# Identity matmuls ahead of TensorE's waits, and an earlier load of the mask's plane

**Trace summary.** How to read it: one execution, slowest core, us unless ns; L and a number is a source line. 1 busy time by engine, 2 the same in 40 slices (tenths; PEclk the granted TensorE clock), 3 DMA queues, 4 the chain that set the end, 5 groups by cost and what they waited for, 6 DMA issues and landing times. The chain is left out here.

```text
span 1402.9 us, 24764 instructions; the slowest of 8 cores (1387.9 to 1402.9 us)
## 1 busy us (share of the span) xinstructions
PE 1299.0 (93%) x8983; PEld 1206.3 (86%) x8983; DVE 1051.4 (75%) x1907; ACT 597.4 (43%) x1230; POOL 407.7 (29%) x539
## 2 busy tenths in 40 slices
PE   3799999999999999999999978999796988889996
PEld 3799999999999999999997958999576887889996
DVE  6877877777777777777757458999745775688976
ACT  6522233333333322233344245676543424466654
POOL 5711111111221111111112003667215866213320
PEclk9999999999999999999999999999999998999999
DMA  5111111111111111111101054222005212268864
GB/s 168 61 46 46 53 47 46 54 53 58 56 46 46 46 46 46 53 46 48 54 29 66 6 155 124 63 90 91 23 20 192 66 44 65 65 214 254 269 220 122
DMA packets 61849, 115.69 MB, mean 82 GB/s; under 512 B 20105, under 2 KB 26249, under 8 KB 61474
## 3 DMA queue, kind: packets, MB, share of 16 engines
q1 hardware_dynamic: 60002, 109.99, 25.3%
q10 hardware_dynamic: 1584, 2.95, 0.5%
q0 software_dynamic: 144, 1.18, 0.2%
HBM read 108.63 MB, written 5.46 MB: 81 GB/s over the span
## 5 line engine op out<-in xcount | busy, mean ns | idle before, releaser
L1185 PE MATMUL ffn_bank<-ffn_planes_b,ffn_wc 128*128 128x264 f32 x1848 | 251.3, 285 | 2.4 <-POOL ffn_planes_b L857 2.4
L1185 PEld LDWEIGHTS ffn_bank<-ffn_planes_b,ffn_wc 128*128 128x128 f32 x1848 | 236.2, 189 | 2.6 <-issue 2.6
L231 PE MATMUL ffn_bank<-o_d,o_a 128*128 128x512 f32 x960 | 226.7, 395 | 2.8 <-DVE o_d L956 2.8
L231 PEld LDWEIGHTS ffn_bank<-o_d,o_a 128*128 128x128 f32 x960 | 180.1, 189 | 43.2 <-DVE o_d L956 3.0
L847 POOL TENSOR_TENSOR ffn_s<-ffn_quarter 128x512 f32<-128x512 f32 x22 | 28.4, 1289 | 547.6 <-DMA ffn_quarter<-in_ffn_up 544.1
L1185 PE MATMUL ffn_bank<-ffn_planes_a,ffn_wc 128*128 128x256 f32 x1320 | 175.7, 283 | 0.9 <-POOL ffn_wc L851 0.5
L1002 DVE SCALAR_TENSOR_TENSOR o_x<-ffn_bank,o_x 128x512 f32<-128x512 f32 x280 | 172.9, 679 | 0.0
L1185 PEld LDWEIGHTS ffn_bank<-ffn_planes_a,ffn_wc 128*128 128x128 f32 x1320 | 165.9, 190 | 1.5 <-POOL ffn_wc L851 0.7
L688 ACT COPY ffn_part<-ffn_bank 128x256 f32<-128x256 f32 (+1 forms) x132 | 49.6, 375 | 262.3 <-PE ffn_bank L1185 259.3
L951 DVE TENSOR_TENSOR ffn_wc<-ffn_quarter,ffn_wc 128x512 fp32r<-128x512 f32 x129 | 101.9, 791 | 78.4 <-ACT ffn_wc L665 78.1
L665 ACT CAST ffn_wc<-ffn_quarter 128x512 fp32r<-128x512 f32 x132 | 82.0, 621 | 53.4 <-PE ffn_bank L1185 51.1
(11 more groups left out here) (469 smaller groups left out, 2802.2 us busy)
## 6 DMA issues: line engine op xcount, KB each, us to landing
ea_raw<-in_w_last SPq DMA_DIRECT2D x60, 512.0 KB, 4.9
qk_w_mix<-in_w_mix SPq DMA_DIRECT2D x30, 512.0 KB, 4.2
ffn_quarter<-in_ffn_up SPq DMA_DIRECT2D x44, 256.0 KB, 2.7
ffn_quarter<-in_ffn_gate SPq DMA_DIRECT2D x44, 256.0 KB, 2.8
xT<-in_ffn_down SPq DMA_DIRECT2D x22, 512.0 KB, 4.1
mf_raw_d<-in_ffn_down SPq DMA_DIRECT2D x44, 256.0 KB, 5.5
o_x<-in_x SPq DMA_DIRECT2D x7, 512.0 KB, 11.0
ea_raw<-in_w_mix SPq DMA_DIRECT2D x7, 512.0 KB, 6.0
```

The lines of the kernel that those rows point to most:

```text
L231: mm = nc.tensor.matmul(out, stationary(k)[a], moving(k)[b], start=(start and at == 0 and i == 0), stop=(stop and 3 * at + i == n - 1))
L1185: mm = nc.tensor.matmul(out, wc[:, ring(n, c), low, k], b[:, k], start=(fresh and k == 0 and i == 0), stop=(k == KD // 2 - 1 and i == 2), ...
```

**Old kernel.**

| | before |
|---|---|
| median of 3 runs | 1403.9 us (1401.79 to 1421.4) |
| the profiled execution | 1404.73 us |
| its span, slowest of 8 cores | 1402.9 us (1387.9 to 1402.9) |
| TensorE matmul busy | 1299.0 us (93%) |
| VectorE busy | 1051.4 us (75%) |
| ScalarE busy | 597.4 us (43%) |
| GpSimd busy | 407.7 us (29%) |
| mean granted TensorE clock, slowest core | 0.971 |

**Computes.**

```python
x = x + 0.5 * swiglu(rms_norm(x, ffn1_norm), ffn1_w_gate, ffn1_w_up, ffn1_w_down)
h = rms_norm(x, mix_norm)
(qa, ka, va, qi, ki, wi, qb, kb, vb, zb, bb, ab, gate_a, gate_b) = split_columns(h @ w_in)
oa = dsa(qa, qi, wi, ka, va, ki)       # indexer scores, top 256 keys (68 for a sample), softmax over them
ob = gated_deltanet(qb, kb, vb, zb, bb, ab, ...)  # causal conv, silu, chunked delta rule, gated norm
merged = sigmoid(gate_a) * (oa @ w_branch_a) + sigmoid(gate_b) * (ob @ w_branch_b)
x = x + merged @ w_out
x = x + 0.5 * swiglu(rms_norm(x, ffn2_norm), ffn2_w_gate, ffn2_w_up, ffn2_w_down)
y = rms_norm(x, final_norm)            # also returned: new k, v, indexer k, conv and delta states
```

**Change tried.** A helper multiplies the identity by itself into PSUM that is free at that point. It is called 3 to 9 matmuls at a time, in every stage, ahead of waits of TensorE or at the end of a stage. The plane's load goes to another buffer, waits for less, and its add comes ahead of the last gates.

```diff
@@ -221,6 +221,12 @@
 
     def __init__(self, ident, rest):
         self.ident, self.rest = ident, rest
+
+
+def keep_busy(nc, out, ident, n):
+
+    for _ in range(n):
+        nc.tensor.matmul(out, ident, ident, start=True, stop=True)
 
 
 def three_passes(nc, out, stationary, moving, ks, start=True, stop=True):
@@ -1135,6 +1141,9 @@
                 pe.wait_ge(h_ready, i + 1)
                 for k_half in range(2):
                     if p == SAMPLES:
+                        if k_half == 0:
+                            free_of(0, False, False)
+                            keep_busy(nc, quadrant(0, 0, 0)[:, 0, :], ident[:], 5)
                         pe.wait_ge(formed, formed_by(("lo22", 0), ("T2", 0), ("T3", 0)))
                         out = bank[3][:, 0:D // 8].rearrange("p (a k t) -> p a k t", a=2, t=SEQ_S)[:, k_half]
                     else:
@@ -1148,6 +1157,12 @@
 
             def product(n, c, r):
                 out = bank[{C_A11: Y, C_A12: W, C_S2: Y, C_S1: Z, C_S3: Y, C_S4: Z, C_A22: Y}[c][r]][:, 0:RAN[r]]
+                if n == 0 and c == C_A11 and r == 0:
+                    free_of(0, False, False)
+                    keep_busy(nc, out[:, 0:P], ident[:], 5)
+                if n == 0 and c == C_S2 and r == 1:
+                    free_of(4, True, False)
+                    keep_busy(nc, bank[DOWN[0]][:, 0:P], ident[:], 5)
                 wait_w_low(pe, n, c)
                 if n == 0:
                     name = ("lo11", "lo21", "T2", "T1", "T3", "lo22", "T4")[c]
@@ -1187,6 +1202,9 @@
                 mm.then_inc(multiplied, 1)
 
             def down_proj(n):
+                if n == 0:
+                    free_of(4, True, False)
+                    keep_busy(nc, bank[DOWN[0]][:, 0:P], ident[:], 5)
                 pe.wait_ge(dn_lo, n + 1)
                 for m in range(NO):
                     t, columns = DOWN_ORDER[m // 2], slice(m % 2 * 512, m % 2 * 512 + 512)
@@ -1244,6 +1262,8 @@
                     product(n, c, r)
                 if n < DOWNS:
                     down_proj(n)
+            pe.wait_ge(added, NO * DOWNS)
+            keep_busy(nc, bank[DOWN[0]][:, 0:P], ident[:], 5)
 
 
 def project_small(nc, x, ident, down, gain, hT, w_small, va, keys, small, xT, out_d, stored, const, const_in):
@@ -1356,6 +1376,8 @@
                     mm = nc.tensor.transpose(norm.pT[(2 * NT + i) % 4][:, b, 0:r], x.tile(t, slice((k + b) * P, (k + b + 1) * P)),
                                              ident[0:r, 0:r])
                 mm.then_inc(x_turned, 1)
+            pe.wait_ge(copied, NT)
+            keep_busy(nc, bank[0][:, 0:P], ident[:], 3)
 
 
 def project_own(nc, const, hT, weights, q8, qi, keys, kT, kiT, plane, plane_in):
@@ -1481,6 +1503,7 @@
                 turn(i)
             for n in range(NB):
                 if n == 0:
+                    keep_busy(nc, p_out[0][:, 0, 0:P], const.ident[:], 9)
                     pe.wait_ge(first_lo, 1)
                     side_by_side(nc, p_out[0][:, :, 0:NOWN], lambda k: (w_hi[:, 0, k, :], w_lo[:, 0, k, :]),
                                  lambda k: hT[:, :, k, own], range(KD // 2), range(KD))
@@ -1586,6 +1609,7 @@
                     pe.wait_ge(cleared, 1)
                     nc.tensor.matmul(p_logit[u % 4][0:SEQ_S, 0:n], qi[:, h // 2, P:NOWN], keysT[:, h % 2, :],
                                      start=True, stop=True).then_inc(logits, 1)
+            keep_busy(nc, p_keys[:, 0, :], const.ident[:], 5)
 
 
 
@@ -1637,7 +1661,7 @@
         own_joined, q_first = s.sem("own_joined"), s.sem("q_first")
         JOINED = LAST - 2
         old_part = padded[:, PAD:]
-        plane = padded[:, 0:SEQ]
+        plane = square[:, 0:SEQ]
         plane_kept = s.sem("plane_kept")
         block = s.block()
 
@@ -1684,8 +1708,7 @@
                 wait_split(sp, n - RAW)
                 weights.load(sp, Q_BLOCKS + n)
                 if n == len(order) - 1:
-                    sp.wait_ge(conv_done, ADDS * NKV)
-                    sp.wait_ge(tailed, NKV)
+                    sp.wait_ge(conv_done, ADDS * (NKV - 1))
                     sp.dma_start(plane, plane_in).then_inc(plane_kept, 16)
 
         @block.scalar
@@ -1923,12 +1946,12 @@
             for j in range(JOINED, NOWN_BLOCKS - 2):
                 split(j + 2)
             nc.vector.tensor_scalar(own, own, TAKEN, UNSELECTED, ALU.not_equal, ALU.mult)
+            dve.drain()
             convolve_last()
+            dve.wait_ge(plane_kept, 16)
+            nc.vector.tensor_tensor(own, own, plane, ALU.add)
             for j in range(JOINED, NOWN_BLOCKS):
                 join_own(j)
-            dve.drain()
-            dve.wait_ge(plane_kept, 16)
-            nc.vector.tensor_tensor(own, own, plane, ALU.add)
 
         @block.tensor
         def _(pe):
@@ -1951,6 +1974,7 @@
                                         lambda k: (hT_hi[:, k, a:b], hT_lo[:, k, a:b]), ks, ks[0] == 0, ks[-1] == KD - 1)
 
                 if i == 0:
+                    keep_busy(nc, p_kv[0][:, 0:P], const.ident[:], 4)
                     pe.wait_ge(first_lo, 1)
                     part(0, range(KD // 2))
                 wait_split(pe, n)
@@ -2000,6 +2024,8 @@
                     sum_squares(i - 1)
             for j in range(LAST, NOWN_BLOCKS):
                 project_own_block(j)
+            pe.wait_ge(small_ready, 2)
+            keep_busy(nc, p_small[:, 0:P], const.ident[:], 5)
 
 
 def attend(nc, const, decays, small, a_log, dt_bias, q8, kT, va, scores, cache_k, cache_v, aT, sums, inv_norm, tail, new_conv,
@@ -2133,9 +2159,12 @@
             for j in range(4):
                 mm = nc.tensor.transpose(p_oT[:, j, :], o_tok[:, j * P:(j + 1) * P], const.ident[:])
             mm.then_inc(o_turned, 1)
+            pe.wait_ge(topped, HEADS)
+            keep_busy(nc, p_s[(HEADS - 1) % 2][:, 0:P], const.ident[:], 3)
             pe.wait_ge(normed, U)
             pe.wait_ge(oT_ready, 1)
             nc.tensor.transpose(p_oT[0:HD, 0, :], o_s[:], const.ident[:]).then_inc(o_turned, 1)
+            keep_busy(nc, p_s[(HEADS - 1) % 2][:, 0:P], const.ident[:], 3)
 
         @block.vector
         def _(dve):
@@ -2594,6 +2623,8 @@
                 if at:
                     pe.wait_ge(y_kept[p], joined[n] + at)
                 else:
+                    if p == 0 and n in (0, NTP - 1):
+                        keep_busy(nc, p_z[0][:, 0, :], ident, 9 if n == 0 else 4)
                     pe.wait_ge(y_spread, n + 1)
                 for h in range(H2):
                     mm = nc.tensor.matmul(p_z[p][:, h, :], low[:, n % KEPT, H2 * p + h, :], Y[:, n % 2, H2 * p + h, :], start=True,
@@ -2601,6 +2632,10 @@
                 mm.then_inc(z_done[p], 1)
 
             def y_level(n, at, p):
+                if n == NTP - 2 and at == 0 and p == 0:
+                    pe.wait_ge(y_kept[0], joined[n])
+                    pe.wait_ge(x_kept[0], squared[n])
+                    keep_busy(nc, p_yx[0][:, 0, :], ident, 4)
                 pe.wait_ge(z_kept[p], joined[n] + at + 1)
                 if at:
                     pe.wait_ge(x_kept[p], squared[n] + at)
@@ -2772,6 +2807,7 @@
             for h in range(HB):
                 mm = nc.tensor.matmul(p_yx[0][:, h, :], kdec[:, NTP % FADED, h, :], V_of[:, h, :], start=True, stop=True)
             mm.then_inc(ss_done, 1)
+            keep_busy(nc, front_0[:, 0, :], ident, 7)
 
         @block.vector
         def _(dve):
@@ -3485,6 +3521,8 @@
             def down(b):
                 half, n = halves[b]
                 wait_d_low(pe, b)
+                if b == 0:
+                    keep_busy(nc, p_down[0][:, 0:P], const.ident[:], 3)
                 pe.wait_ge(prod_low, n + 1)
                 if b == NF - 1:
                     pe.wait_ge(up_reduced, NF)
@@ -3494,6 +3532,7 @@
                     if d == KH - 1 or b == 2 * NF - 1:
                         mm.then_inc(d_used, 1)
 
+            keep_busy(nc, p_b[0][:, 0:P], const.ident[:], 4)
             pe.wait_ge(ab_low, 2)
             for n in range(KD):
                 wait_low(pe, SLOTS + n // 2)
```

**Estimate beforehand.** The prediction took TensorE to be full for most of the span, with the change acting only at stage joints and first steps of chains. It summed 1403.9 - 11 (clock) - 2 (plane) = 1391 us, range 1382 to 1401.

**Effect.** The edit saved 0.62% of the run time.

The kernel after the change takes 1393.2 us (median of 20 runs) against 1403.7 us before (20 runs); the ratio is 0.9938, 95% interval 0.9919 to 0.9957. The profiled execution took 1392.3 us, and its slowest core 1390.5 us.

The account below looks back on a forecast made before the run.

Parts of the forecast that it names:

- The step that TensorE finds its clock at half where it has waited: At joints between stages and first steps of chains: after waits TensorE runs 4 us stretches at granted clock 0.50.
- The step that all falls avoided would give about 20 us, of which 11 were counted: About eleven half-clock stretches on covered waits, 2 to 5 us of work each: all avoided about 20 us, 11 counted.
- The step that little would come from stages that VectorE sets: Several stretches lie in stages VectorE sets (start of first feed-forward part, merge), one reason for counting 11 us, not 20.
- The step that the plane's wait of 2.3 us goes: End of the selection: with the plane loaded earlier, the 2.3 us wait goes and the add stays, giving about 2 us.
- The step that the matmuls cost little: At the covered waits: the few small matmuls stand inside TensorE's idle time, so they should cost little.
- the way to a slower kernel: Fillers don't hold the clock and delay ready work half a microsecond at some twenty places: 6 to 8 us above, about 1409.
- The clock's term: Half-clock falls avoided at TensorE's covered waits, counted as 11 us of gain.

**Why the prediction was right, and which term was too large.**

**The outcome and its cause.** The kernel became 10.5 us faster by medians, 1403.7 to 1393.2 us; forecast were 1391 us and a gain of 13. The main cause is TensorE's clock: its work on real products at a granted clock of 0.50 (half-clock work, below) fell from 61 to 32 us per core. With the identity matmuls alone the typical span of a core (the median of a die's four cores, in the mean over undisturbed dies) fell by 5.9 us, from 1395.9 to 1390.0 us; with the plane moved already they took it from 1393.2 to 1386.2 us, by 7.0. The plane alone gave 2.7 us. With the plane moved and the added waits kept, but no matmuls, the span was 1394.2 us, so it is the matmuls and not the waits.

A smaller part is not the clock. The indexer's scores had no half-clock work before or after, and yet the stage became 0.5 us shorter: TensorE waits there for a load, 1.3 us before and 0.8 us after in the mean of eight cores, and 1.7 us with the plane moved and no identity matmuls. Why is not shown. The prediction had no such term.

**The step that TensorE finds its clock at half where it has waited.** Right, though not on every core. In the first products of the wide projection, of attention, of the delta rule's first solve and of the merge the granted clock was 0.50 before and is 1.00 after. Those are the two levels, 1.2 and 2.4 GHz. That the clock itself is the price, and not some other cost of a wait, shows in a run without any identity matmul: all cores waited 2.57 us ahead of the small projection, one kept its clock and took 70.2 us for the stage, another lost it and took 71.8 us. The Trainium skill, page "TensorE: Matmul & The Clock Gate", section "HAM oscillation — how this bites in real kernels", describes the same thing, work that starts cold after each wait; the trace agrees at the four places named, at 0.50.

**The step that all falls avoided would give about 20 us, of which 11 were counted.** The mechanism held and the size was off: this term measured 5.9 to 7.0 us. Half-clock work did fall by 29 us per core, and at half of its time each that would be 14 us. Half of that or less came back.

One reason is that the price depends on the stage. In the small projection, where TensorE's products follow one another without a pause, 3.4 us of half-clock work cost 1.6 us. In the scores, on five cores of two executions without identity matmuls, 3.4 us cost 1.5 to 1.7 us (13.4 to 13.6 us from the load to the next stage, against 11.9). In attention it cost 0.8 us: with the waits and no matmuls two cores kept their clock and took 46.5 us, two had 3.4 us of half-clock work and took 47.3. In the delta rule 6.7 us less of it gave 0.6 us. The same section of the Trainium skill reckons half of the throttled time as lost. The small projection agrees with it (1.6 of 3.4 us); attention and the delta rule do not, and there the measurement decides.

Another is that the identity matmuls cost time themselves: 0.2 us with one call in the small projection and 0.2 us with two in attention. Over all 18 calls that would be some 2 to 4 us, an estimate from these two stages.

A third is that an avoided fall can come back later in its stage. The wide projection now starts at full clock on all eight cores. But behind groups of eighteen narrow matmuls in its midst the clock fell on five of eight cores before and on all eight after, and with the identity matmuls alone the stage took 149.8 us, against 149.7 before. They won nothing there.

In the merge the chain that ends last shows both sides. Before, the first eight products and a later group, by start and duration:

```profile
1221.39 2.19 PE mf_p L254 x8
...
1238.90 3.40 PE mf_p L254 x16
```

After, the same two groups:

```profile
1211.13 1.26 PE mf_p L260 x8
...
1227.70 3.77 PE mf_p L260 x16
```

The first group gained 0.9 us, and the later one lost 0.4 us again. The clock fell there before too (0.63 from 1240 to 1244 us, on another core), and now does so a little sooner (0.73 and 0.84 from 1226 to 1234 us). Over all cores the falls moved: before, all eight lost their clock for 3.4 us some 43 to 46 us into the merge, and after none did; but on five cores a fall of 10.2 us now begins 13 us into it.

**The step that little would come from stages that VectorE sets, the first feed-forward part and the merge.** Wrong for these two. They gave 2.0 and 1.2 us by the profiled executions before and after, and 1.3 and 1.2 us in the mean of six, two or three of them with identity matmuls in these stages; that is as much as the small projection's 1.3. In the merge it is nearly half of the 2.7 us of half-clock work that went. Little came instead from attention (0.5 us) and the delta rule (0.6 us, within the scatter of its cores), and nothing from the wide projection.

**The step that the plane's wait of 2.3 us goes, for about 2 us.** Right, a little low: 2.7 us by the typical span of the run with the plane alone, and 5.5 to 3.4 us on VectorE between the last convolution and the next stage.

**The step that the matmuls cost little, and the way to a slower kernel.** Half a microsecond at each of some twenty places (10 us, where the prediction added up 6 to 8) did not come. In the small projection and in attention the stage takes 0.2 us more than on a core that keeps its clock without them (70.4 against 70.2, 46.7 against 46.5 us), and the added waits cost about 1 us in all, near the scatter. The clock's term was too large by 4 to 5 us and the plane's too small by less than 1; that the total of 13 came as near as it did to the 10.5 us of the medians is in part luck, as the typical spans give 9.7.

**Open.** After the change the query projection took 1.0 us longer in the profiled execution, with a fall behind its second wait on seven of eight cores; in the run with the matmuls alone six of eight cores had none and the stage took 22.5 us. Nothing I ran tells what decides between the two. Where one matmul was enough, place by place, was not taken apart either: one at each place gave 4.6 us although half-clock work stayed at 49 us per core, against 55 with none. Half of that difference would be 3 us; about 1 us more is the shorter wait for the load in the scores.

**What to carry to other kernels.**

Look for stretches where TensorE is busy at a granted clock of 0.50 behind a wait, and price them stage by stage: where the following products run without a pause, half of that time was to be won (here 1.6 us for 3.4 us of half-clock work), in attention a quarter, in the delta rule about a tenth, within its scatter. A few matmuls into unused PSUM in front of such a wait cost 0.1 to 0.2 us a call in the two stages where it can be read. Look behind them for the place that takes the fall over, as it did in the wide projection. A load that nobody waits for until the end of a stage is worth asking for earlier: 2.7 us for a change of buffer.

**What the runs showed of the hardware that was not expected.**

Whether the clock falls after one and the same wait varies from core to core: at the start of the small projection, after 2.6 us of idle TensorE, it fell on all eight cores before, and on seven of eight both with the plane alone and with the added waits but no identity matmuls.

It also fell where TensorE was never idle by the profile. Before the change, on the slowest core, behind eighteen narrow matmuls of one column each in the wide projection (the timeline, then the stretches of 4 us):

```profile
882.70 1.97 PE L1980 MATMUL sp_p_sum<-const,sp_products 128*128 128x1 f32 x18
884.61 0.66 PE L231 MATMUL sp_p_kv<-h_hT,sp_w_hi 128*128 128x352 f32 x1
...
880.00:884.00 4.00, 4.00 (x37) 4.00 (x35) 3.78 (x6) 1.79 (x5) 2.53 (x4) 1.00 0.23 43
884.00:888.00 4.00, 4.00 (x19) 3.96 (x20) 3.78 (x5) 3.29 (x6) 0.00 (x0) 0.57 0.25 92
```

TensorE reads as busy 4.00 of 4 us in both, and the second is at 0.57. The wide projection has four such groups of eighteen. In six profiled executions every fall between 20 and 100 us into the stage began within 1.5 us of the end of one of them. With the identity matmuls at the stage's start this happened on all 24 cores of three executions, without them on 13 of 24. Identity matmuls behind these groups were not tried.
